# One block for nine phases: entry counted in a semaphore, and three projection parts issued ahead of TensorE's wait

## The chip, the cores and the metric

The kernel runs on one core of a Trainium2 chip. Five engines each run their own instruction stream: TensorE (PE, with its weight loads shown apart as PEld), VectorE (DVE), ScalarE (ACT), GpSimd (POOL) and SyncE (SP, which issues the DMAs). They wait for each other through counting semaphores. The metric is the device time of one execution in microseconds; lower is better.

## What is computed

One hybrid decoder layer on 1024 tokens of width 1024, with 16 learned meta tokens ahead of them: RMSNorm, one wide projection, four heads of HGRN2 and four heads of gated DeltaNet, an output projection, a residual and a last RMSNorm. The reference, cut to what matters here:

```python
u = rmsnorm(h, norm_w)
proj = jnp.einsum('btd,dc->btc', u, w_in)            # 1024 -> 4*512 + 4*512 + 8 columns
hg_q, hg_f, hg_i, hg_z, gd_qkv, gd_z, gd_a, gd_b = jnp.split(proj, ...)
o_hg = causal_mixer(hgrn2_chunk, (q, k, v, logf), S0)              # 4 heads of 128
y_hg = gated_rmsnorm(o_hg, hg_z, hg_norm_w)
qkv = jax.nn.silu(causal_conv(gd_qkv, conv_w))
o_gd = causal_mixer(gdn_chunk, (gq, gk, gv, g, beta), S0g)         # 4 heads of 128
y_gd = gated_rmsnorm(o_gd, gd_z, gdn_norm_w)
out = h + jnp.einsum('btc,cd->btd', concat(y_hg, y_gd), w_out)     # then rmsnorm, meta tokens dropped
```

## The kernel before

**Phases.** The program is a row of nine phases: the front (norms, the first head's DeltaNet projection), and then for each head h a phase `phase_gd(h)`, which prepares DeltaNet's chunk matrices, and a phase `phase_hg(h)`, which runs HGRN2's levels and DeltaNet's recurrence. There are 9 chunks of 128 tokens, in 3 groups of 3. The phases meet at eight borders.

**The projection under it.** All phases carry a part of the wide projection, in fp32 split into a high and a low half: each product is three matmuls (high by high, high by low, low by high). A "weight tile" is 1024 x 128 columns of `w_in`. It comes by DMA into `w_raw`, ACT casts it into `w_high` (`split_high`, L268), POOL subtracts for `w_low` (`split_low`, L276). It is used in three "pieces" of some 350 tokens, and a piece is 8 "parts" of three matmuls each (`project_part`, L258). So a phase has 4 x 3 x 8 = 96 parts, numbered n = 0 to 95, and the tile of the next phase's first pieces is split in the phase ahead. A finished piece lies in one of two PSUM banks (`proj`), from which ACT takes it (`take_piece` L287, `take_gd_front` L301, `take_gd` from L1301). The last phase multiplies the outputs by `w_out` instead (`out_part`, L1113), with 512 columns a matmul.

**Order.** The order on every engine is written by hand. A table `parts` in each phase says how many parts PE issues behind each step of the head's own work; the same table tells ACT and POOL which piece to take there. In `phase_gd` the steps are A1, A2, A3 for each group, "blocks", then for three levels i = 4, 5, 6 the products Y (PE), their copies to SBUF (ACT, L1922, into `gd_xk`), a step B1 of parts, the products Z (PE L2082, out of those copies), a step B2 of parts, and for i < 6 the transposes TM (PE L2080) with their copies (ACT L1932, into `gd_m`). In `phase_hg` a step "lead" of four parts comes first, then for each group the products "gram" 0 to 7: gram 0 needs `hg_k` (DVE L1436), gram m needs two halves of `level_x` for level m - 1, one from POOL (L1231, L1234) and one from DVE (L1449). DVE and POOL go from level to level in turn: DVE extends `f_prefix` (L1458), POOL extends `f_suffix` (L1242), and each needs the other's last.

**Borders.** Every phase is a `nc.Block()` of its own. At its end each engine drains and all five meet in a barrier; then SP clears the phase's semaphores (there are two sets, which take turns) and each engine branches to its part of the next block. Rows of the barrier carry the line of the `with`: L371 (front), L1742 (`phase_gd`), L1046 (`phase_hg`).

**SP's queue in `phase_gd`.** `move_blocks` sends 16 x 16 diagonal blocks to another layout (`blk_k`, L1803), waits until DVE has scored the last group, loads `decay` for the next head, waits for DVE's inversion of the blocks (`blk_solved`), and sends the inverses back (`blk_n` L1810, `blk_m` L1815). DVE and POOL widen them to `gd_n` and `gd_m` (L1820), which the products Y and Z of level 4 need. Behind that SP loads the weight tiles 3 and 4 (L243).

## Time and profile before

| | |
|---|---|
| median of 3 runs | 728.11 us (727.39 to 728.21) |
| profiled execution | 727.87 us |
| span in its trace | 726.2 us (1.7 us lie outside) |
| PE busy | 706.3 us, 97% |
| DVE, POOL, ACT busy | 436.0, 351.9, 304.3 us |
| granted TensorE clock, mean | 0.998 of full speed |

Busy time of PE is the union of its matmuls, whose ends are modelled: a 352-column matmul is shown with 0.32 us, but in a row of them one starts every 0.16 us. So an idle stretch that the trace shows between two matmuls is about 0.16 us shorter than the time that PE lost there. A wait is shown with the instruction that ended it; "PEq" is PE's sequencer, that is, the barrier's own instructions.

### The profile page before, as it was taken

To read this page: it belongs to the slowest core of one execution; us is meant where nothing else is said; L and a number is where in the kernel's file an instruction comes from. 1 tells how busy PE (TensorE), PEld (TensorE's weight loads), DVE (VectorE), ACT (ScalarE), POOL (GpSimd) and SP (SyncE) were. 2 spreads that over 40 slices of the span, in tenths; PEclk is the share of its full clock that TensorE was granted. 3 is DMA by queue.
4 is the path that set the end of the run, shared out by engine and by line. 5 is a ranking of instruction groups with operands and counts; after the bars stand their busy time and mean duration, and the time that the engine had idled before them with its cause. 6 is when DMAs were issued, how large, how long until landed. Compare 5 with 4: busy or idle time off the path is not lost. (4 is left out here: it accounts for less than half of the span.)

```text
span 726.2 us, 13528 instructions
## 1 busy us (share of the span) xinstructions
PE 706.3 (97%) x4858; PEld 678.3 (93%) x4858; DVE 436.0 (60%) x1018; ACT 304.3 (42%) x800; POOL 351.9 (48%) x471
## 2 busy tenths in 40 slices
PE   7999999999999999999999999999999999999995
PEld 7799999999999999999999999999999998888884
DVE  6845356279882472598934634989436257776257
ACT  6644431635544315445444154445442352232333
POOL 5782332257562422376714232767342557756333
PEclk9999999999999999999999999999999999999999
DMA  8355332221213317450639141202244306221004
GB/s 265 35 65 84 29 34 57 50 29 31 36 33 61 53 42 64 21 39 17 40 51 71 40 69 25 35 9 48 51 67 152 86 32 209 68 64 52 30 36 195
DMA packets 63989, 44.93 MB, mean 62 GB/s; under 512 B 17438, under 2 KB 59044, under 8 KB 63924
## 3 DMA queue, kind: packets, MB, share of 16 engines
q1 hardware_dynamic: 63924, 44.07, 33.7%
q8 instruction: 39, 0.64, 0.3%
q14 instruction: 26, 0.21, 0.1%
HBM read 35.82 MB, written 7.65 MB: 60 GB/s over the span
## 5 line engine op out<-in xcount | busy, mean ns | idle before, releaser
L258 PE MATMUL proj<-uTh,w_high 128*128 128x352 f32 (+4 forms) x768 | 261.6, 341 | 2.4 <-PEq L1742 2.4
L258 PE MATMUL proj<-uTh,w_low 128*128 128x352 f32 (+4 forms) x768 | 246.0, 320 | 0.0
L258 PE MATMUL proj<-uTl,w_high 128*128 128x352 f32 (+4 forms) x768 | 245.5, 320 | 0.0
L258 PEld LDWEIGHTS proj<-uTh,w_high 128*128 128x128 f32 x768 | 145.3, 189 | 3.3 <-issue 3.1
L258 PEld LDWEIGHTS proj<-uTl,w_high 128*128 128x128 f32 x768 | 145.3, 189 | 0.0
L258 PEld LDWEIGHTS proj<-uTh,w_low 128*128 128x128 f32 x768 | 144.4, 188 | 0.0
L276 POOL TENSOR_TENSOR w_low<-w_raw,w_high 128x256 fp32r<-128x256 f32 (+1 forms) x54 | 71.7, 1328 | 84.0 <-ACT w_high L268 36.6
L1242 POOL TENSOR_TENSOR f_suffix<-f_suffix,f_prefix 128x192 f32<-128x192 f32 x84 | 55.5, 661 | 27.7 <-DVE f_prefix L1458 21.2
L1662 PEld LDWEIGHTS mix<-level_x 128*128 128x128 f32 x448 | 60.7, 191 | 3.4 <-issue 1.2
L1662 PE MATMUL mix<-level_x 128*128 128x64 f32 x448 | 59.8, 266 | 0.0
L1505 DVE SCALAR_TENSOR_TENSOR conv_out<-conv_in,hg_taps,conv_out 128x352 f32<-128x352 f32 (+2 forms) x81 | 51.7, 638 | 0.5
L1234 POOL TENSOR_TENSOR level_x<-hg_k,f_suffix 128x192 f32<-128x192 f32 (+1 forms) x72 | 45.7, 634 | 9.4 <-PE mix L1662 7.2
L1449 DVE TENSOR_TENSOR level_x<-hg_q,f_prefix 128x192 f32<-128x192 f32 (+1 forms) x84 | 46.2, 550 | 2.5
L1458 DVE TENSOR_TENSOR f_prefix<-f_prefix 128x192 f32<-128x192 f32 x84 | 45.9, 546 | 0.5
L1479 DVE COPY_PREDICATED hg_scores<-mask_st,mix 128x192 f32<-128x192 uint8 (+1 forms) x84 | 33.7, 401 | 17.6 <-PE mix L1662 16.7
L1113 PE MATMUL proj<-uTh,w_high 128*128 128x512 f32 x96 | 41.3, 430 | 0.7 <-PEq L1742 0.7
L1113 PE MATMUL proj<-uTh,w_low 128*128 128x512 f32 x96 | 37.9, 395 | 0.0
L1113 PE MATMUL proj<-uTl,w_high 128*128 128x512 f32 x96 | 37.9, 395 | 0.0
L880 ACT ACTIVATE gd_o<-mix,gd_cc 128x128 f32<-128x128 f32 x32 | 11.7, 366 | 60.5 <-DVE gd_r L870 60.5
L2060 DVE COPY_PREDICATED gd_n<-mask_ts,mix 128x384 f32<-128x384 uint8 (+1 forms) x24 | 13.1, 546 | 39.1 <-PE mix L2082 38.5
L268 ACT CAST w_high<-w_raw 128x1024 fp32r<-128x1024 f32 x27 | 28.2, 1044 | 8.6 <-DMA w_raw<-in_w_in 7.3
L1222 POOL MEMSET f_suffix<- 128x384 f32 x12 | 5.0, 417 | 45.9 <-POOLq L1742 45.6
(308 smaller groups left out, 1397.0 us busy)
## 6 DMA issues: line engine op xcount, KB each, us to landing
w_raw<-in_w_in SPq DMA_DIRECT2D x32, 512.0 KB, 8.3
x_tile<-in_x SPq DMA_DIRECT2D x8, 512.0 KB, 6.7
w_raw<-y_scratch SPq DMA_DIRECT2D x8, 384.0 KB, 4.4
decay<-gamma_scratch SPq DMA_DIRECT2D x4, 576.0 KB, 3.7
landing<-in_w_out SPq DMA_DIRECT2D x4, 512.0 KB, 8.0
landing<-in_x SPq DMA_DIRECT2D x3, 512.0 KB, 6.4
out_y<-landing SPq DMA_DIRECT2D x3, 512.0 KB, 2.6
y_scratch<-gd_y SPq DMA_DIRECT2D x6, 192.0 KB, 1.8
```

The costliest lines, as they stand in the source:

```text
L258: last = pe.matmul(acc[:, 0:tw], w[j % 2][:, k, :], u[:, k, t0:t0 + tw], start=(k == 0 and i == 0), stop=(k == KT - 1 and i == 2))
L268: act.copy(wh[n % 2][:, :, :], raw[(n - 1) % 2][:, :, :]).then_inc(w_high, 1)
L276: last = pool.tensor_tensor(wl[n % 2][:, ks, :], raw[(n - 1) % 2][:, ks, :], wh[n % 2][:, ks, :].bitcast(F32), ALU.subtract)
L1113: last = pe.matmul(pbank[idx % 2][:, :], y[t % 2][:, k, :], wo_half(w, k, half), start=(k == 0 and i == 0), stop=(k == OUT_K - 1 and i == 2))
L1234: pool.tensor_tensor(xv_[:, :, 0, :], kv_[:, :, 0, :], sv_[:, :, 0, :], ALU.mult).then_inc(x_even, 1)
L1242: pool.tensor_tensor(sv_[:, :, 0, :], sv_[:, :, 0, :], pv_[:, :, 1, b - 1:b].broadcast_to([P, GW // (2 * b), b]), ALU.mult).then_inc(suf_d ...
L1449: dve.tensor_tensor(xv_[:, :, 1, :], qv_[:, :, 1, :], pv_[:, :, 1, :], ALU.mult).then_inc(x_odd, 1)
L1458: dve.tensor_tensor(pv_[:, :, 1, :], pv_[:, :, 1, :], pv_[:, :, 0, b - 1:b].broadcast_to([P, GW // (2 * b), b]), ALU.mult).then_inc(pre_do ...
L1479: dve.copy_predicated(acc, msk, src).then_inc(bank_free(plan, ("gram", g, m)), 1)
L1505: dve.scalar_tensor_tensor(out=out_, in0=cin[idx % 3][:, tap:tap + tw], scalar=cw[:, tap, kind:kind + 1], in1=out_, op0=ALU.mult, op1=ALU. ...
L1662: last = pe.matmul(ap[:, i * P // 2:(i + 1) * P // 2], both, halves(both, 1 << (m - 1))[:, :, 1, :], start=True, stop=True)
L2060: dve.copy_predicated(part3(dst[:, gs]), msk.unsqueeze(1).broadcast_to([P, GC - lo, P]), src).then_inc(bank_free(plan, ("Z", i, g)), 1)
```

## The change

- All phases go into one `nc.Block()`, opened at the start (`whole`). The barrier between phases is gone. In its place stands one semaphore, `border`: each engine but PE ends a phase with `leave` (a drain that adds 1), PE adds 1 with the first matmul of its lead-in, and each engine begins a phase with `meet` (it waits for 5 times the number of the phase). SP clears the semaphores of the phase before in its next phase, behind its `meet`.
- PE ends every phase with `lead_in` (ahead of the last phase `out_lead_in`): it waits for the next phase's first weight tile (`w_low`) and for ACT's taking of the piece before the last (`piece_out`), and issues the first 3 of the next phase's 96 parts. Only then comes its `meet`.
- The tables `parts` begin at 3. In `phase_hg` the step "lead" keeps 1 part instead of 4, so all other steps keep their parts. In `phase_gd` all steps keep their number of parts and hold parts numbered 3 higher; the last step, "end", has 2 instead of 5.
- In `phase_gd` (but for the last head) the load of weight tile 3 stands ahead of SP's wait for the inverted blocks. Its cast on ACT (`split_high(act, 4)`) stands behind the Y copies of level 4 and the exponential, and its `split_low` behind POOL's `gd_m`, no longer at the take of piece 8.

```diff
+    whole = ExitStack()
+    block = whole.enter_context(nc.Block())
+    border = ctx.enter_context(nc.semaphore("border", num=SEM_LO + 2 * SEM_HALF))
+    ENGINES, LEAD = 5, 3
+    old = []
+    def meet(eng):
+        if phase[0]:
+            eng.wait_ge(border, ENGINES * phase[0])
+    def leave(eng):
+        eng.drain().then_inc(border, 1)
...
     def end_block():
-        nums = [s.num for s in sems.values()]
-        nc.sync.sem_clear(range(min(nums), max(nums) + 1))
+        old[:] = [s.num for s in sems.values()]
...
+                if met is not None and n == 0 and k == 0 and i == 0:
+                    last.then_inc(met, 1)
...
+    def lead_in(pe, kind, low):
+        pe.wait_ge(w_low, low)
+        pe.wait_ge(piece_out, 4 * len(PIECES) - 1)
+        for n in range(LEAD):
+            project_part(pe, n, kind, met=border)
...
-        parts, at = {}, 0
+        parts, at = {}, LEAD
         for key in steps:
-            n = {"lead": 4, "end": 10}.get(key[0], 4 if key[:2] == ("rec", NG - 1) else 2)
+            n = {"lead": 4 - LEAD, "end": 10}.get(key[0], 4 if key[:2] == ("rec", NG - 1) else 2)
...
-        names, parts, at = [], {}, 0
+        names, parts, at = [], {}, LEAD
...
-                    elif idx in (2, 5) or more and idx == 8:
+                    elif idx in (2, 5):
                         split_high(act, idx // 3 + 2)
...
                 if more:
                     load_decay(sp, h + 1, dec_in)
+                    load_weights(sp, 3, tile_cols("gd", GD_KINDS[0], h + 1))
                 sp.wait_ge(blk_solved, 1)
...
                 if more:
-                    load_weights(sp, 3, tile_cols("gd", GD_KINDS[0], h + 1))
                     load_weights(sp, 4, tile_cols("gd", GD_KINDS[1], h + 1))
...
                         for g in range(NG):
                             expand(pool, M, blk_m, g).then_inc(m_set, 1)
+                    if more:
+                        split_low(pool, 4)
...
                     if more:
                         decay_exp(act, i - BASE, dec_sub, dec_exp)
+                        if i == BASE:
+                            split_high(act, 4)
                     take_hg(act, parts[("B1", i)])
...
                 project(pe, parts[("end",)])
+                if more:
+                    lead_in(pe, "gd", 4)
+                else:
+                    out_lead_in(pe, 4)
```

PE at the border from `phase_gd(0)` to `phase_hg(0)`, before: the last matmuls on 336 tokens are the old phase's, those on 352 the new one's lead, L1658 is gram 0 (of the twelve lead matmuls the first three and the last three stand here).

```order
L258 MATMUL proj<-uTh,w_low 128x336
L1742 UNCONDITIONAL_BRANCH
L1598 UNCONDITIONAL_BRANCH
L258 MATMUL proj<-uTh,w_high 128x352
L258 MATMUL proj<-uTl,w_high 128x352
L258 MATMUL proj<-uTh,w_low 128x352
...
L1658 MATMUL mix<-hg_q,hg_k 128x128 x2
```

The same place in the changed kernel, where L277 is `project_part` and L1721 is gram 0 (of the nine matmuls ahead of the branch the last three stand here).

```order
L277 MATMUL proj<-uTh,w_low 128x336
...
L277 MATMUL proj<-uTh,w_high 128x352
L277 MATMUL proj<-uTl,w_high 128x352
L277 MATMUL proj<-uTh,w_low 128x352
L1660 UNCONDITIONAL_BRANCH
L277 MATMUL proj<-uTh,w_high 128x352
L277 MATMUL proj<-uTl,w_high 128x352
L277 MATMUL proj<-uTh,w_low 128x352
L1721 MATMUL mix<-hg_q,hg_k 128x128 x2
```

Nine of the twelve matmuls moved to the front of the branch, behind which PE now waits; three are left between the wait and gram 0.

ACT in `phase_gd(0)`, from the Y copies of level 4 (L1922) to those of level 5, before: `hg_v` (piece 8) and `hg_z` (piece 9) are takes, L268 is the cast of weight tile 3, L1932 the copies of TM, L330 the exponential of `decay`.

```order
L1922 COPY gd_xk<-mix 128x256
L1922 COPY gd_xk<-mix 128x384 x2
L330 ACT_TABLE_LOAD
L330 ACTIVATE decay<-decay 128x384
L287 ACTIVATE hg_v<-proj 128x336
L268 CAST w_high<-w_raw 128x1024
L1932 COPY gd_m<-mix 128x256
L1932 COPY gd_m<-mix 128x384 x2
L1922 COPY gd_xk<-mix 128x256
L1922 COPY gd_xk<-mix 128x384 x2
L330 ACTIVATE decay<-decay 128x384
L287 ACT_TABLE_LOAD
L287 ACTIVATE hg_z<-proj 128x336
```

The same stretch in the changed kernel (L1993 the Y copies, L376 the exponential, L314 the cast, L2005 the copies of TM, L333 the takes).

```order
L333 ACTIVATE hg_v<-proj 128x336
L1993 COPY gd_xk<-mix 128x256
L1993 COPY gd_xk<-mix 128x384 x2
L376 ACT_TABLE_LOAD
L376 ACTIVATE decay<-decay 128x384
L314 CAST w_high<-w_raw 128x1024
L2005 COPY gd_m<-mix 128x256
L2005 COPY gd_m<-mix 128x384 x2
L333 ACT_TABLE_LOAD
L333 ACTIVATE hg_z<-proj 128x336
L1993 COPY gd_xk<-mix 128x256
```

Piece 8 now stands ahead of level 4's Y copies, and piece 9, with a load of ScalarE's function table, ahead of level 5's.

SP in `phase_gd(0)`, before, between the blocks' way out and the next phase (L315 is the load of `decay`):

```order
L1803 DMA blk_k<-blk_e 8x16x16 x9
L315 DMA decay<-gamma_scratch 128x1152
L1810 DMA blk_n<-blk_inv 128x1x16 x3
L1813 DMA blk_scratch<-blk_invT 72x256
L1810 DMA blk_n<-blk_inv 128x1x16 x6
L1815 DMA blk_m<-blk_scratch 128x9x16
L243 DMA w_raw<-in_w_in 128x8x128 x2
```

And changed (L262 is the weight load):

```order
L1866 DMA blk_k<-blk_e 8x16x16 x9
L361 DMA decay<-gamma_scratch 128x1152
L262 DMA w_raw<-in_w_in 128x8x128
L1874 DMA blk_n<-blk_inv 128x1x16 x3
L1877 DMA blk_scratch<-blk_invT 72x256
L1874 DMA blk_n<-blk_inv 128x1x16 x6
L1879 DMA blk_m<-blk_scratch 128x9x16
L262 DMA w_raw<-in_w_in 128x8x128
```

One of the two weight loads moved ahead of the way back of the blocks.

## Rows read from the trace of the kernel before

**Rows 1.** The page: the span, and PE's busy time, share and instructions.

```profile
span 726.2 us, 13528 instructions
PE 706.3 (97%) x4858; PEld 678.3 (93%) x4858; DVE 436.0 (60%) x1018; ACT 304.3 (42%) x800; POOL 351.9 (48%) x471
```

**Rows 2.** PE's waits: what waited, on what: us in total, times, longest.

```profile
PE proj L258 <- PEq L1742: 2.4, 3, 0.8
PE mix L2080 <- PEq L1046: 2.4, 3, 0.8
PE mix L2080 <- PEq L371: 0.8, 1, 0.8
PE proj L1113 <- PEq L1742: 0.7, 1, 0.7
```

**Rows 3.** Timeline, border to `phase_hg(0)`: start us, us, engine, line, tiles, [idle before].

```profile
149.91 0.32 PE L258 MATMUL proj<-uTh,w_low 128*128 128x336 f32 x1
150.27 0.45 ACT L287 ACTIVATE hg_z<-proj 128x336 f32<-128x336 f32 x1 [3.25 <-PE proj L258]
151.02 0.41 DVE L1423 COPY hg_fcur<-f_ab 128x2 f32<-128x2 f32 x1 [3.85 <-remote]
151.02 0.41 PE L258 MATMUL proj<-uTh,w_high 128*128 128x352 f32 x1 [0.79 <-PEq L1742]
```

**Rows 4.** Barrier row of that border (L1742): ns min/median/max, start us.

```profile
L1742 ACTq DRAIN  x1: 479/479/479, 150.3 to 150.3; - x1
```

**Rows 5.** Timeline, the opening of `phase_hg(0)`: gram 0, gram 5, gram 6 and their inputs.

```profile
151.68 0.48 DVE L1436 TENSOR_SCALAR hg_k<-hg_th,hg_fcur 128x384 f32<-128x384 f32 x1
153.03 0.61 PE L1658 MATMUL mix<-hg_q,hg_k 128*128 128x128 f32 x4
160.65 0.61 DVE L1449 TENSOR_TENSOR level_x<-hg_q,f_prefix 128x128 f32<-128x128 f32 x1
161.41 0.63 PE L1662 MATMUL mix<-level_x 128*128 128x64 f32 x4
163.18 0.32 PE L258 MATMUL proj<-uTh,w_low 128*128 128x352 f32 x1
163.44 0.63 PE L1662 MATMUL mix<-level_x 128*128 128x64 f32 x4
```

**Rows 6.** Windows, levels 1 to 4 there: us, each engine's busy us (instructions), clock.

```profile
154.80:161.90 7.10, 7.10 (x56) 6.99 (x54) 6.05 (x16) 2.30 (x7) 6.44 (x11) 1.00 0.24 30
```

**Rows 7.** Timeline, the last phase: the tightest input of a gram, and gram 4.

```profile
605.44 0.63 DVE L1449 TENSOR_TENSOR level_x<-hg_q,f_prefix 128x128 f32<-128x128 f32 x1
607.44 0.55 PE L1662 MATMUL mix<-level_x 128*128 128x64 f32 x4
```

**Rows 8.** Timeline of `phase_gd(0)`, levels 4 and 5: ACT, and PE's Z of level 5.

```profile
127.90 1.28 ACT L330 ACT_TABLE_LOAD   x1
129.19 0.52 ACT L330 ACTIVATE decay<-decay 128x384 f32<-128x384 f32 x1
132.90 1.11 ACT L1932 COPY gd_m<-mix 128x256 f32<-128x256 f32 x3
133.90 1.00 ACT L1922 COPY gd_xk<-mix 128x256 f32<-128x256 f32 x2
136.28 1.95 PE L2082 MATMUL mix<-gd_xk,gd_m 128*128 128x128 f32 x16
```

**Rows 9.** `phase_gd(0)`: POOL's second cast, SP, DVE's and PE's use of the blocks.

```profile
108.27 2.39 POOL L276 TENSOR_TENSOR w_low<-w_raw,w_high 128x1024 fp32r<-128x1024 f32 x1 [3.06 <-DVE gd_qk L1978]
117.55 1.99 SPq L1810 DMA_DIRECT2D blk_n<-blk_inv  x3
125.26 0.56 DVE L1820 TENSOR_TENSOR gd_n<-blk_n,blk_mask 128x384 f32<-128x384 f32 x1 [1.37 <-DMA blk_n<-blk_inv]
125.41 1.95 PE L2082 MATMUL mix<-gd_n,gd_xv 128*128 128x128 f32 x16
w_raw<-in_w_in SPq DMA_DIRECT2D x32, 512.0 KB, 8.3
```

More of the change, by code:

```diff
@@ new lines, in _ @@
+        early_high(3)
+        first_tap(1)
+        take_gd_front(act, 6, split=False)
+        take_gd_front(act, 7, split=False)
+        for g in range(NG):
+            decay_exp(act, g, dec_sub, dec_exp)
+        conv_end(0)
+        conv_end(1)
+        take_gd_front(act, 8, split=False)
+        early_high(4)
+        first_tap(2)
+        take_gd_front(act, 9, split=False)
+        take_gd_front(act, 10, split=False)
+        conv_end(2)
+        take_gd_front(act, 11, split=False)
+        leave(act)
@@ new lines, in fin_low, with out_part @@
+        def fin_low(pool, which):
+            for f in which:
+                n, t, cnt = FIN[f]
+                pool.wait_ge(y_high, f + 1)
+                pool.tensor_tensor(last_ys(wl, n, t, cnt), last_from(n, t, cnt),
+                                   last_ys(wh, n, t, cnt).bitcast(F32), ALU.subtract).then_inc(y_low, 1)
+        def out_part(pe, n):
+            idx, k = divmod(n, OUT_K)
+            t, half = divmod(idx, 2)
+            if k == 0:
+                if idx >= 2:
+                    pe.wait_ge(piece_out, idx - 1)
+                if t and not half:
+                    pe.wait_ge(w_low, t)
+            last = out_products(pe, n)
+            if k == OUT_K - 1:
+                last.then_inc(piece_done, 1)
@@ new lines, in _ @@
+        @block.gpsimd
+        def _(pool):
+            meet(pool)
+            pool.wait_ge(par, 1)
+            for g in range(NG):
+                scale_rows(pool, g)
+                if g == 1:
+                    split_low(pool, 1)
+            freed(pool, plan, ("qs", NG - 1))
+            pool.tensor_tensor(rr[:, 1, :], ss[:, 1, :], neg_half[:, 0:1].broadcast_to([P, NC]), ALU.pow
+                               ).then_inc(rq_done, 1)
+            for key in order:
+                if key == ("A1", 2):
+                    freed(pool, plan, ("qk", NG - 1))
+                if key == ("blocks", 1):
+                    pool.wait_ge(blk_turned, 1)
+                    if more:
+                        pool.wait_ge(dec_sub, NG)
+                take_low(pool, parts[key])
+                if key == ("blocks", 1):
+                    pool.wait_ge(m_in, 16)
+                    for g in range(NG):
+                        expand(pool, M, blk_m, g).then_inc(m_set, 1)
+                    if more:
+                        split_low(pool, 4)
+            if not more:
+                wo_lows(pool, range(4))
+                y_split_low(pool, 4)
+            leave(pool)
@@ L1919, in _ @@
+                    decay_exp(act, i - BASE, dec_sub, dec_exp)
+                    if i == BASE:
+                        split_high(act, 4)
+                take_hg(act, parts[("B1", i)])
+                if not more and i < LEVELS - 1:
+                    wo_highs(act, ((0, 1), (2, 3, 4))[i - BASE])
+                if i < LEVELS - 1:
                     for g in range(NG):
@@ L2133, in hybrid_layer @@
     phase_hg(HEADS - 1)
+    whole.close()
+    nc.sync.sem_clear(range(min(old), max(old) + 1))
     nc.all_engine_barrier()
```

2587 lines of the change are left out of this document (1282 added, 1305 removed).

## The prediction

> **What bounds the kernel now.** The page comes first: PE is busy for 706.3 of 726.2 us [rows 1], so only what shortens PE's line or its waits can count. PE's waits come next [rows 2]. Inside the phases the list has nothing; it has the eight borders, each with some 0.8 us behind the barrier (three at L1742 with 2.4, three at L1046 with 2.4, one at L371 with 0.8, one ahead of L1113 with 0.7). Then the timeline of one border [rows 3]: PE's last matmul starts at 149.91, and in an unbroken row the next would start 0.16 later, at 150.07. It starts at 151.02. So a border costs **0.95 us**, 0.16 more than the idle time that the trace writes beside it, because the last matmul is shown with its modelled end. The reason lies on ACT: it can take the last piece only when PE has finished it, from 150.27 to 150.72, its drain ends at 150.78 [rows 4], and the barrier needs another 0.24 before DVE and PE start. Eight borders make 8 x 0.95 = 7.6 us, and that is all that this change can win.
>
> A wait list with nothing inside the phases does not mean that PE has room there: the modelled ends reach 0.16 us past the next start and hide short gaps. So I read the matmuls' starts at the opening of the HGRN2 phases, where a head start on PE would be spent first.
>
> **The lead-in.** Nine matmuls of 352 columns at 0.16 us last 1.44 us, so PE comes to its new wait at 150.07 + 1.44 = 151.51. The last of the five counts is ACT's at about 150.8 [rows 3, 4]. PE's wait is met 0.7 us before PE reaches it and costs nothing; the margin would go if ACT's take (0.45) became 0.7 longer. Ahead of the last phase the lead-in is longer (512 columns). The lead-in's own waits are on work done earlier: the piece before the last, and a weight tile that is split well ahead. So PE's 0.95 us are filled at each border. What matters is whether they are kept.
>
> **Four borders into DeltaNet phases.** The next phase begins for everybody with PE's transposes of `xk`, which now start behind the lead-in: 0.48 us later on the clock (1.44 - 0.95 = 0.49), with three parts already done. ACT, POOL and DVE hang on these transposes, and between the steps PE still issues as many parts as before. Nothing gets less cover, only the last step is shorter, by the three parts that now come at the border. I take the whole 4 x 0.95 = **3.8 us**. The bound below is nothing.
>
> **Three borders into HGRN2 phases that carry a projection.** Here the steps keep their parts, so PE comes to everything 0.95 us earlier, while DVE starts only some 0.1 us earlier (the barrier's second hop is gone: about 150.92 instead of 151.02 [rows 3]).
> - Gram 0 needs `hg_k`, which DVE ends at 152.16 [rows 5], so now about 152.06 and with the signal 152.15. PE would be there at 150.07 + 4 x 0.48 = 151.99 (it started at 153.03 before). It loses some 0.15.
> - Grams 1 to 4 had about a microsecond of room and keep some.
> - Gram 5 started at 161.41, and its input from DVE ended at 161.26 (160.65 + 0.61) [rows 5]: a room of 0.15, which is about what a signal takes. Gram 6 already waited: the matmul ahead of it started at 163.18, the next place was 163.34, it started at 163.44. So from gram 5 on PE goes at the pace of DVE and POOL, and these cannot go faster: in the 7.1 us ahead of it POOL is busy for 6.44 and DVE for 6.05 [rows 6], each waiting only for the other. They began 0.1 us earlier, and DVE waited a little for PE in between; I give the chain **0.2 us** in all.
>
> So of 0.95 us PE gives 0.75 back at grams 5 to 7. Later groups have room, so what is left then stays: 3 x 0.2 = **0.6 us**, between 0 (the chain starts no earlier) and 3 x 0.95 = 2.9 (the chain is carried along).
>
> **The border into the last phase.** There each part has 512 columns, PE takes longer from gram to gram, and the tightest input I found is ready at 606.07 (605.44 + 0.63) for a gram at 607.44 [rows 7]: 1.4 us of room for 0.9 (its idle time is 0.7 [rows 2], and its last matmuls have only 272 columns). I take all **0.9 us**.
>
> **The moved takes on ACT.** The table of parts starts at 3, so in the DeltaNet phases pieces end three parts earlier in the row of steps, and piece 9 is now taken ahead of level 5's Y copies. It needs another function table than the exponential before it. In the trace a table load is 1.28 us and the next function starts 0.01 us behind it (127.90 + 1.28, then 129.19) [rows 8]. Even if the copies of TM ended no earlier than now, at 134.01 (132.90 + 1.11), the Y copies would start at 134.01 + 1.28 + 0.45 (the take [rows 3]) = 135.74 instead of 133.90. Two of them take 1.00 together, the first, on two chunks of three, less than half, so it ends by 136.2, and PE wants it at 136.28; the other two follow at 0.5 us, PE's three groups of Z (4, 6 and 6 of 16 matmuls in 1.95) at 0.5 and 0.7 [rows 8]. In fact TM's copies come earlier, since the cast of tile 3, which held them up, waits for its load no more. Cost: nothing; by the later bound hardly 0.1 us is to spare, so the other end is 0.5 us in each of three phases if the copies slip. The number of table loads stays the same.
>
> The Trainium skill, ScalarE: Activation LUTs, section "What ACT_TABLE_LOAD costs", speaks against this: it gives about 1283 ns for the load and about 1380 ns of drain, 2.66 us for each switch. The trace agrees with the first figure and shows nothing of the second. By the page the Y copies would begin 1.4 us later still, by the trace they don't; what that would come to is the second rival.
>
> **SP's queue.** Weight tile 3 is now issued once POOL's second cast has freed its buffer, at 110.66 (108.27 + 2.39) [rows 9], behind `decay`. It takes about 8.3 us to land, so until 119 or so. The way back of the blocks starts at 117.55, three small transfers in 1.99 us and six more and two larger ones behind, so until 124 or so; the first may queue behind the load's last packets for a microsecond. DVE's third widening, the one that PE is nearest to, runs 125.26 to 125.82 and waits for the last transfers, issued some 4 us behind the load's end; PE's product begins with the first group at 125.41 and gets to the third about 1 us later. Cost: nothing. The gain of the earlier load is on ACT and not on PE's path.
>
> **The sum.** 3.8 + 0.6 + 0.9 = 5.3 us off the profiled execution's 727.87 us gives 722.6. The median of the runs shown is 0.24 above that execution; between the two I predict **722.7 us**.
>
> **Rivals.**
> 1. *All eight borders are kept.* If DVE and POOL in the HGRN2 phases are held by PE more than I read (a busy engine may also be a slowed one), the opening moves along: 727.9 - 7.6 = 720.3 us. For it: DVE waits for PE's grams here and there. Against it: gram 6 waits already, and POOL's 6.44 of 7.1 us.
> 2. *The table load holds up Z.* If a switch from the exponential cost twice its row (2 x 1.28), the first Y copy would end at 136.2 + 1.28 = 137.5, 1.2 us behind the Z that wants it. Three DeltaNet phases have the exponential, so 3.6 us are lost of the 5.3: 722.7 + 3.6 = 726.3 us. Half of that slip gives 724.5. For it: hardly any room by the later bound. Against it: the exponential at 129.19 sits right behind its load [rows 8]. The Trainium skill's 2.66 us for a switch would come to about this time.
> 3. *The wait is only moved.* If the count of a border came more than 1.44 us behind PE's last matmul (a branch on ACT or POOL ahead of the drain, a slow drain), PE would stand behind its lead-in as it stands now behind its phase, and the HGRN2 openings would give the rest back: 727 to 728 us, no change. Against it: all engines but ACT are at the barrier long before, and ACT's drain ended 0.06 us behind its last instruction.
> 4. *Slower: the weight load blocks the blocks.* If tile 3's 512 KB are still in the rings when the small transfers are issued, all nine land behind them. With the whole load ahead (8.3 us) less about 1 us of PE's room, PE would stand some 7 us before level 4 in each of three phases: 21 us, less the 5.3 won, makes 722.7 + 21 = 744 us. It decides from the point at which the load lands later than about 123. Against it: it is issued 7 us ahead of the blocks.
>
> **How the numbers follow.** My forecast (with the HGRN2 openings anywhere from 0 to 0.4 us each, so 722 to 723.5) has 0.55, rival 1 and what lies toward it 0.17, rival 2 and its halves 0.17, rival 3 0.07, rival 4 0.04. The range from 720.2 to 725.2 holds the forecast, rival 1 and the half slips; rival 2 in full, 3 and 4 are left out. About 0.2% (1.5 us) is what a measurement of this kernel can tell from no change. Faster by more: the forecast, rivals 1 and most of 2, 0.89; within it 0.07; slower 0.04.
>
> **What the changed profile would show.** PE's waits should have no row of a barrier. At each border the matmuls should run on at 0.16 us with ACT's last take beside them. In the HGRN2 phases a wait of some 0.7 us should appear at grams 5 to 7, on `level_x`, and PE should leave gram 7 only some 0.2 us ahead of where the border alone puts it; if it doesn't, the first rival is right. Z of level 5 should follow its parts without a gap, or the second is. The first widening of `blk_n` should end no more than a microsecond later than before, counted from the phase's start. I am wrong altogether if PE shows a gap behind its lead-in.

## The result, and the profile after

The changed kernel takes **722.53 us** (median of 4 runs, 722.36 to 722.64) against 728.06 us (median of 4, 727.39 to 728.21) for the kernel before: 5.5 us less, a ratio of 0.9922 with a 95% interval of 0.9908 to 0.9937. The prediction was 722.7 us. The profiled execution is 722.45 us with a span of 720.5 us, 5.7 us less than before [rows 1].

The span and the busy time of each engine:

```profile
span 720.5 us, 13477 instructions
PE 706.0 (98%) x4858; PEld 678.3 (94%) x4858; DVE 442.9 (61%) x1018; ACT 304.9 (42%) x800; POOL 352.1 (49%) x471
```

PE's work is the same (706.0 against 706.3 us), so all of the gain is idle time. PE's waits in full (what waited, on what, us in total, times, longest):

```profile
PE mix L837 <- DMA prm_rows<-in_gdn_norm_w: 2.9, 1, 2.9
PE mix L834 <- POOL tri L496: 2.0, 1, 2.0
PE mix L845 <- DVE u_part L693: 1.4, 3, 0.8
PE mix L1725 <- DVE level_x L1510: 0.8, 3, 0.3
```

The first three belong to the kernel's start, ahead of all borders. The four barrier rows of [rows 2] are gone. One row is new: a gram (L1725) waits for DVE's `level_x` once in each of the three HGRN2 phases that carry a projection.

The timeline of the border into `phase_hg(0)`, to be held against [rows 3]:

```profile
148.86 0.32 PE L277 MATMUL proj<-uTh,w_low 128*128 128x336 f32 x1
149.01 0.32 PE L277 MATMUL proj<-uTh,w_high 128*128 128x352 f32 x1
149.21 0.45 ACT L333 ACTIVATE hg_z<-proj 128x336 f32<-128x336 f32 x1 [3.30 <-PE proj L277]
149.73 0.47 DVE L1484 COPY hg_fcur<-f_ab 128x2 f32<-128x2 f32 x1 [2.19 <-ACTq L209]
150.47 0.32 PE L277 MATMUL proj<-uTh,w_high 128*128 128x352 f32 x1
150.98 0.71 PE L1721 MATMUL mix<-hg_q,hg_k 128*128 128x128 f32 x4
```

The first matmul of the new phase (352 columns) starts 0.15 us behind the last one of the old (336), while ACT takes the last piece beside it. DVE starts when the last count has come, at 149.73. PE gets to its own wait after nine matmuls, at 150.47, 0.74 us behind that, and runs on.

The opening of `phase_hg(0)`, to be held against [rows 5]: DVE's `hg_k` and its `level_x` of level 4, and on PE the recurrence's solve (L903), gram 5 and gram 6:

```profile
150.45 0.48 DVE L1497 TENSOR_SCALAR hg_k<-hg_th,hg_fcur 128x384 f32<-128x384 f32 x1
153.37 0.49 PE L903 MATMUL mix<-gd_r,gd_m 128*128 128x128 f32 x2
159.42 0.62 DVE L1510 TENSOR_TENSOR level_x<-hg_q,f_prefix 128x128 f32<-128x128 f32 x1
160.18 0.63 PE L1725 MATMUL mix<-level_x 128*128 128x64 f32 x4 [0.25 <-DVE level_x L1510]
162.21 0.63 PE L1725 MATMUL mix<-level_x 128*128 128x64 f32 x4
```

From the start of `hg_k` to the start of that `level_x` it is 8.97 us, as before (160.65 - 151.68 [rows 5]). So DVE and POOL do not follow PE: their chain has its own length. Gram 6 stands 13.35 us behind the old phase's last matmul (162.21 - 148.86), before 13.53 (163.44 - 149.91 [rows 3, 5]). Of the border's microsecond 0.18 us is left.

`phase_gd(0)`, ACT from the cast to level 5's Y copies and PE's Z of level 5 (L2159), to be held against [rows 8]:

```profile
129.94 1.03 ACT L314 CAST w_high<-w_raw 128x1024 fp32r<-128x1024 f32 x1
132.97 1.19 ACT L2005 COPY gd_m<-mix 128x256 f32<-128x256 f32 x3 [2.00 <-PE mix L2157]
134.17 1.28 ACT L333 ACT_TABLE_LOAD   x1
135.47 0.45 ACT L333 ACTIVATE hg_z<-proj 128x336 f32<-128x336 f32 x1
135.81 1.13 ACT L1993 COPY gd_xk<-mix 128x256 f32<-128x256 f32 x3
136.66 1.05 PE L2159 MATMUL mix<-gd_xk,gd_m 128*128 128x128 f32 x8
```

The table load and the take stand ahead of the Y copies, the take starts 0.02 us behind its load, and Z runs without a wait.

To see each border by itself, PE's line is cut into stretches: from the start of the last projection matmul of one phase to that of the next (a lead-in belongs to the phase that it leads into), so that every stretch holds the same 288 projection matmuls and what lies between them; the last one runs to PE's last matmul. In us, from the profiled executions:

| stretch | before | changed | e1 | e2 | e9 |
|---|---|---|---|---|---|
| `phase_gd(0)` | 67.83 | 66.81 | 67.65 | 67.21 | 67.81 |
| `phase_hg(0)` | 80.58 | 80.39 | 80.41 | 80.39 | 80.33 |
| `phase_gd(1)` | 67.84 | 66.84 | 67.66 | 67.21 | 66.81 |
| `phase_hg(1)` | 80.57 | 80.40 | 80.29 | 80.29 | 80.33 |
| `phase_gd(2)` | 67.83 | 66.84 | 67.64 | 67.21 | 66.81 |
| `phase_hg(2)` | 80.50 | 80.40 | 80.42 | 80.39 | 80.33 |
| `phase_gd(3)` | 67.83 | 66.80 | 67.65 | 67.11 | 66.77 |
| last phase | 123.54 | 122.55 | 123.35 | 122.61 | 122.55 |

The last three columns are experiments that follow. The changed kernel profiled again (e5) gives each stretch of its column to 0.08 us, while its runs differ by several tenths; so small differences are read here. A DeltaNet stretch is 1.0 us shorter than before, an HGRN2 stretch 0.1 to 0.2, the last one 1.0.

### The profile page after: what moved, and what is told of

Read it like the earlier page. It is cut to its first block, busy times and chain, and to the rows that moved or that the text cites. A ratio compares the mean times of both kernels' runs of the same rounds, so it can differ in the third digit from the quotient of the medians.

```text
span 720.5 us, 13477 instructions
## 1 busy us (share of the span) xinstructions
PE 706.0 (98%) x4858; PEld 678.3 (94%) x4858; DVE 442.9 (61%) x1018; ACT 304.9 (42%) x800; POOL 352.1 (49%) x471
## 4 chain that ended last, share of the span: by engine, by line
PE 92%; DVE 3%; POOL 2%; issue 1%; ACT 1%; DMA 0%; SPq 0%; DVEq 0%; POOLq 0%; ACTq 0%
PE proj L277 48%; PE proj L296 9%; PE mix L2159 8%; PE mix L1725 6%; PE mix L1756 3%; PE mix L2157 3%; PE mix L1707 2%; PE mix L845 1%; PE mix L909 1%; PE mix L894 1%; PE mix L1701 1%; PE mix L903 1%; PE mix L829 1%; PE mix L1697 1%; PE mix L911 1%
## 5 line engine op out<-in xcount | busy, mean ns | idle before, releaser
L277 PE MATMUL proj<-uTh,w_high 128*128 128x352 f32 (+4 forms) x768 | 260.9, 340 | 0.0
L277 PE MATMUL proj<-uTh,w_low 128*128 128x352 f32 (+4 forms) x768 | 245.7, 320 | 0.0
L277 PE MATMUL proj<-uTl,w_high 128*128 128x352 f32 (+4 forms) x768 | 245.2, 319 | 0.0
L277 PEld LDWEIGHTS proj<-uTh,w_high 128*128 128x128 f32 x768 | 145.1, 189 | 0.2
L277 PEld LDWEIGHTS proj<-uTl,w_high 128*128 128x128 f32 x768 | 145.0, 189 | 0.0
L277 PEld LDWEIGHTS proj<-uTh,w_low 128*128 128x128 f32 x768 | 144.2, 188 | 0.0
L1725 PEld LDWEIGHTS mix<-level_x 128*128 128x128 f32 x448 | 60.5, 191 | 4.8 <-issue 2.8
L1725 PE MATMUL mix<-level_x 128*128 128x64 f32 x448 | 59.8, 266 | 0.8 <-DVE level_x L1510 0.8
L1519 DVE TENSOR_TENSOR f_prefix<-f_prefix 128x192 f32<-128x192 f32 x84 | 47.6, 567 | 2.3 <-POOL f_suffix L1299 2.0
L314 ACT CAST w_high<-w_raw 128x1024 fp32r<-128x1024 f32 x27 | 28.2, 1045 | 0.8 <-SPq L1219 0.8
```

The costliest lines, as they stand in the source:

```text
L277: last = pe.matmul(acc[:, 0:tw], w[j % 2][:, k, :], u[:, k, t0:t0 + tw], start=(k == 0 and i == 0), stop=(k == KT - 1 and i == 2))
L314: act.copy(wh[n % 2][:, :, :], raw[(n - 1) % 2][:, :, :]).then_inc(w_high, 1)
L1519: dve.tensor_tensor(pv_[:, :, 1, :], pv_[:, :, 1, :], pv_[:, :, 0, b - 1:b].broadcast_to([P, GW // (2 * b), b]), ALU.mult).then_inc(pre_do ...
L1725: last = pe.matmul(ap[:, i * P // 2:(i + 1) * P // 2], both, halves(both, 1 << (m - 1))[:, :, 1, :], start=True, stop=True)
```

## The experiments

The theory: a border is ACT's take and drain, which a lead-in covers and a cheaper signal does not; what PE gains is kept ahead of DeltaNet phases, and spent again at the opening of HGRN2 phases, on a chain of DVE and POOL that does not start with PE. The rivals that these runs test: the barrier itself was the cost; the lead-in helps at all eight borders alike; the moves of loads and casts were not needed. Medians are given; each group of runs was timed beside the kernel before on its own chip (728.27 for e1 to e4, 728.83 for e5 to e8, 728.10 for e9 to e11). The spans of the kernel before have medians of 726.4 to 726.6 us on all three, so most of the 0.7 us between these medians lies outside the span; ratios of different groups carry them, and across groups the stretches are compared.

### e1: the counts alone

No lead-in; the DeltaNet phase's load and casts as before.

```diff
-    ENGINES, LEAD = 5, 3
+    ENGINES, LEAD = 5, 0
     def lead_in(pe, kind, low):
+        if not LEAD:
+            return leave(pe)
...
```

> One block with counted borders and nothing else: no lead-in, PE drains and adds its count like the others, weight load and casts of the DeltaNet phase as in the kernel before. My theory: the 0.95 us of a border are nearly all ACT's take of the last piece and its drain, which the count does not shorten; only the barrier's second hop goes, 0.24 us (DVE's first operation of the phase stands 0.87 us behind the start of PE's last matmul in the changed kernel, 1.11 before). Eight times 0.24 is 1.9 us: 726.2 us, 725.9 to 726.8. Rival: the barrier itself is most of the cost; then this kernel has nearly the whole gain, 722.5 to 723.5 us.

Measured: 726.42 us, ratio 0.9975 (0.9965 to 0.9986), 1.85 us less than before. The same border, PE's last matmul of the old phase and the first two of the new:

```profile
149.18 0.32 PE L277 MATMUL proj<-uTh,w_low 128*128 128x336 f32 x1
150.07 0.43 PE L277 MATMUL proj<-uTh,w_high 128*128 128x352 f32 x1 [0.57 <-ACTq L209]
150.34 0.32 PE L277 MATMUL proj<-uTl,w_high 128*128 128x352 f32 x1
```

From start to start it is 0.89 us, before 1.11 [rows 3]: the count saves 0.22. The barrier was not the cost, the take in front of it was. The second matmul comes 0.27 us behind the first instead of 0.16: standing still costs PE a further 0.1 us at this border, which the prediction had not counted. (At a border into a DeltaNet phase, where 128-column transposes follow, it is 0.16 instead of 0.11.) The table shows both halves of the theory: into HGRN2 phases the counts alone save as much as the whole change, into DeltaNet phases only 0.2 of the 1.0 us.

### e2: a lead-in of one part

```diff
-    ENGINES, LEAD = 5, 3
+    ENGINES, LEAD = 5, 1
```

> The changed kernel with a lead-in of one part (0.48 us of PE) instead of three. My theory: the last count stands some 0.87 us behind the start of PE's last matmul, so PE reaches its wait at 0.16 + 0.48 = 0.64 and loses 0.23 to 0.3 at each border; into the HGRN2 phases that is loss that grams 0 to 7 would have taken anyway, so only the five other borders lose: 722.5 + 5 x 0.25 = 723.8 us, 723.3 to 724.4. Rival: the gain goes in proportion to the lead (the counts come as late as 1.4 us); then 0.95 us less are saved at each of five borders: 722.5 + 4.8 = 727.3 us.

Measured: 724.29 us, ratio 0.9944 (0.9931 to 0.9956). PE at the border, the last matmul ahead of its wait and the first behind:

```profile
149.67 0.32 PE L277 MATMUL proj<-uTh,w_low 128*128 128x352 f32 x1
150.09 0.43 PE L277 MATMUL proj<-uTh,w_high 128*128 128x352 f32 x1
```

0.42 us from start to start: 0.26 lost, and the 0.1 of the restart. In the table the DeltaNet stretches are 0.3 to 0.4 us longer than in the changed kernel, the HGRN2 stretches are not, and the last one is only 0.06 longer: its one part of three 512-column matmuls covers nearly all. Together that is 1.5 us; by the medians it is 1.8 (724.29 - 722.53). So the last count comes where the theory has it, and the rival of a gain in proportion to the lead falls.

### e3: load and casts of weight tile 3 where they were

```diff
                 if more:
                     load_decay(sp, h + 1, dec_in)
-                    load_weights(sp, 3, tile_cols("gd", GD_KINDS[0], h + 1))
...
                 if more:
+                    load_weights(sp, 3, tile_cols("gd", GD_KINDS[0], h + 1))
                     load_weights(sp, 4, tile_cols("gd", GD_KINDS[1], h + 1))
...
-                elif idx in (2, 5):
+                elif idx in (2, 5) or more and idx == 8:
                     split_high(act, idx // 3 + 2)
...
-                if idx in (2, 5):
+                if idx in (2, 5) or more and idx == 8:
                     split_low(pool, idx // 3 + 2)
...
-                    if more:
-                        split_low(pool, 4)
...
-                    if i == BASE:
-                        split_high(act, 4)
```

> The changed kernel with its lead-in of three parts, but the load of weight tile 3 behind the blocks and its two casts at the take of piece 8 again, as in the kernel before. My theory: the take of piece 8 now stands ahead of level 4's Y copies on ACT, and the cast behind it waits for a load that ends at about 132.3 us in the first DeltaNet phase; the Y copies start at 133.4 instead of 126.4, and PE's Z of level 4 at some 134 instead of 128.9. Three phases with 5 us each: 738 us, 735 to 741. Rival: Z has room for it or the load comes sooner, so that the move of load and casts was not needed: 722.5 to 724 us.

Measured: 753.49 us, ratio 1.0346 (1.0330 to 1.0362). The direction was right, the size was not. ACT's cast in `phase_gd(0)`, POOL's cast and its `gd_m`, PE's Z of level 4, and PE's wait over the whole run:

```profile
133.13 1.04 ACT L314 CAST w_high<-w_raw 128x1024 fp32r<-128x1024 f32 x1 [7.54 <-DMA w_raw<-in_w_in]
134.26 2.34 POOL L322 TENSOR_TENSOR w_low<-w_raw,w_high 128x1024 fp32r<-128x1024 f32 x1 [10.45 <-ACT w_high L314]
136.56 2.42 POOL L1883 TENSOR_TENSOR gd_m<-blk_m,blk_mask 128x384 f32<-128x384 f32 x3
137.44 3.79 PE L2155 MATMUL mix<-gd_xk,gd_m 128*128 128x128 f32 x16 [7.67 <-POOL gd_m L1883]
PE mix L2155 <- POOL gd_m L1883: 24.4, 3, 8.6
```

ACT is held where it was expected (133.13). But the take of piece 8 lies on POOL's queue too, ahead of `gd_m`: POOL stands before its cast for ACT's, and Z waits for `gd_m`, not for the Y copies, 24.4 us in three phases. And Z's sixteen matmuls then take 3.79 us instead of 1.95 [rows 8]. The window of Z (us, busy us of PE, PEld, DVE, ACT, POOL with instructions, granted clock, DMA share, GB/s):

```profile
137.44:141.20 3.76, 3.76 (x17) 3.76 (x18) 1.02 (x2) 0.00 (x0) 1.54 (x2) 0.50 0.00 0
```

PE stood still for 7.67 us, and then the granted clock over Z was 0.50, that is the lower of its two levels (1.2 and 2.4 GHz); in `phase_gd(0)` of the kernel before it was 1.00 over such a Z. So this wait cost 1.8 us more. The stretch of `phase_gd(0)` is 77.94 us, 11.1 more than in the changed kernel.

### e4: the clears off DVE

The head of the HGRN2 phase clears three tiles on DVE, between `hg_k` and the first extension of `f_prefix`. Here POOL and ACT clear them.

```diff
-            for a in A:
-                dve.memset(a[:, :, :], 0.0)
-            dve.memset(S[:, :], 0.0).then_inc(init, 1)
+            if not more:
...
                 pool.memset(suf[:, :], 1.0).then_inc(suf_init, 1)
+                if more and g == 0:
+                    pool.memset(A[0][:, :, :], 0.0).then_inc(init, 1)
...
                 split_high(act, 1)
+                act.activation(A[1]..., hq[:, 0:GW], ACT.Copy, scale=0.0).then_inc(clear, 1)
+                act.activation(S[:, :], hq[:, 0:P], ACT.Copy, scale=0.0).then_inc(clear, 1)
...
```

> The changed kernel, in the three HGRN2 phases with a projection: the clearing of hg_scores and hg_state (0.78 + 0.17 us of DVE at the phase's opening) is taken off DVE; POOL clears the first score tile behind its first fill, ACT the second one and the state behind its cast. My theory: the chain of DVE and POOL sets gram 5 and 7 and the solve at L903, and it starts late because DVE's first extension of f_prefix stands behind these clears (POOL waits 0.75 us for it at 153.66). Started up to 0.75 us earlier, the stalls of 0.22, 0.42 and 0.14 us go: 3 x 0.7 = 2.1 us off 722.5, so 720.4 us, 719.9 to 721.2. Rival: POOL, back to back from 154.6 to 163.07, is bound by itself or by PE's grams and does not follow: 722.3 to 722.7 us.

Measured: 721.75 us, ratio 0.9910 (0.9896 to 0.9923); the span of the profiled execution is 719.1 us, 1.4 less than that of the changed kernel. The medians differ by 0.8 us and the intervals of the ratios overlap; the HGRN2 stretches are 79.92, 79.92 and 79.85 us, 0.5 shorter each, 1.5 together. A gain, but not the 2.1 us expected. DVE's `hg_k`, its first extension of `f_prefix`, POOL's half of `level_x` beside that, DVE's `level_x` of level 4, and gram 5:

```profile
150.56 0.48 DVE L1501 TENSOR_SCALAR hg_k<-hg_th,hg_fcur 128x384 f32<-128x384 f32 x1
152.53 0.71 DVE L1523 TENSOR_TENSOR f_prefix<-f_prefix 128x192 f32<-128x192 f32 x1
152.50 0.52 POOL L1293 TENSOR_TENSOR level_x<-hg_k,f_suffix 128x128 f32<-128x128 f32 x1
159.06 0.62 DVE L1514 TENSOR_TENSOR level_x<-hg_q,f_prefix 128x128 f32<-128x128 f32 x1
159.82 0.63 PE L1732 MATMUL mix<-level_x 128*128 128x64 f32 x4
```

`hg_k` to `level_x` is 8.50 us instead of 8.97. The start came forward by more, but the first extension, which took 0.35 us in the changed kernel, where POOL stood idle, now takes 0.71 beside POOL. What the chain lost in length (0.47), PE's stretch lost too.

### e5, e6: the early load undone

e5 is the changed kernel again, for comparison on one chip. e6 loads weight tile 3 behind the blocks, with the casts where the change puts them.

```diff
                     load_decay(sp, h + 1, dec_in)
-                    load_weights(sp, 3, tile_cols("gd", GD_KINDS[0], h + 1))
...
                 if more:
+                    load_weights(sp, 3, tile_cols("gd", GD_KINDS[0], h + 1))
                     load_weights(sp, 4, tile_cols("gd", GD_KINDS[1], h + 1))
```

> The changed kernel itself, beside the three others of this call and the kernel before, so that differences of a few tenths of a microsecond are compared on one chip: 722.5 us, 722.2 to 723.0; 5.3 to 5.7 us under the kernel before.

> The changed kernel, but weight tile 3 of the DeltaNet phase is loaded behind the blocks again; its cast stays behind the block copies. My theory: in the first DeltaNet phase the load lands at 133.1 us, the cast (1.03) ends at 134.15 instead of 130.97, the copies of TM, the table load, the take and the first Y copy of level 5 follow it (each where it stands now, 1.2 us later), so Z of level 5 loses 0.6 to 1.0 us against 136.66: 3 x 0.8 = 2.4 us over the changed kernel, 724.9 us (724.2 to 725.7). Rival: the Y copies have more room than I read and the early load wins nothing: within 0.4 us of the changed kernel, 722.5 us.

Measured: e5 722.42 us, ratio 0.9911 (0.9898 to 0.9925); e6 724.41 us, ratio 0.9937 (0.9925 to 0.9950), 2.0 us more. In e6's third DeltaNet phase, ACT's cast and PE's Z of level 5:

```profile
428.14 1.04 ACT L314 CAST w_high<-w_raw 128x1024 fp32r<-128x1024 f32 x1 [3.23 <-DMA w_raw<-in_w_in]
432.39 1.80 PE L2159 MATMUL mix<-gd_xk,gd_m 128*128 128x128 f32 x14 [0.69 <-ACT gd_xk L1993]
```

With the load late, Z waits for the Y copies, 0.7 us here and 0.3 in the second phase; in the first, where the same load landed 1.4 us sooner in the phase, it does not. The stretches of the second and third are 67.34 and 67.73 us, 0.5 and 0.9 longer than in e5. So the room at Z is small, as the prediction's later bound had it, and the early load is worth 1.5 us in this execution, 2.0 by the medians.

### e7: POOL's casts spread

```diff
-                    if more and 2 <= i <= LOW_PARTS + 1:
+                    if more and g and 2 <= i <= LOW_PARTS + 1:
                         split_low(pool, g + 1, i - 2)
+                    if more and not g and i in (0, 3, 4, 5):
+                        split_low(pool, 1, (0, 3, 4, 5).index(i))
```

> The changed kernel, in the three HGRN2 phases with a projection: POOL's four parts of w_low in the first group stand behind levels 0, 3, 4, 5 instead of 2, 3, 4, 5. My theory: the chain of DVE and POOL sets grams 5 to 7, POOL's part at level 2 (0.73 us) is on it, while behind level 0 POOL idles 0.75 us; the stalls of 0.42 at gram 5 and 0.14 at gram 7 go, 3 x 0.55 = 1.65 us: 720.9 us, 720.5 to 721.5. Rival: DVE alone sets gram 5 (its f_prefix, a convolution step of 0.77 and level_x stand in a row ahead of it), POOL's place in it does not matter: 722.5 us, 722.1 to 722.9.

Measured: 721.44 us, ratio 0.9901 (0.9887 to 0.9914), 1.0 us less than e5 by the medians. The HGRN2 stretches (80.16, 80.18 and 80.18 us) are 0.1 to 0.2 shorter than in e5, where 0.55 was expected. DVE's extension at level 3 with POOL's half of `level_x` beside it, and then the start and the level 4 `level_x` of the chain:

```profile
156.15 0.36 DVE L1521 TENSOR_TENSOR f_prefix<-f_prefix 128x192 f32<-128x192 f32 x1 [0.22 <-POOL f_suffix L1299]
156.19 0.63 POOL L1291 TENSOR_TENSOR level_x<-hg_k,f_suffix 128x128 f32<-128x128 f32 x1
150.29 0.48 DVE L1499 TENSOR_SCALAR hg_k<-hg_th,hg_fcur 128x384 f32<-128x384 f32 x1
159.04 0.61 DVE L1512 TENSOR_TENSOR level_x<-hg_q,f_prefix 128x128 f32<-128x128 f32 x1
```

The chain is 8.75 us long, 0.22 shorter. POOL's place in it matters, so the rival (DVE alone) falls; but the part of the cast that now stands behind level 0 takes back half of the gain. Counted from `hg_k`, `level_x` of level 3 starts 0.22 us earlier than in the changed kernel (156.61 - 150.29, there 156.99 - 150.45), and that of level 1 starts 0.23 us later (153.69 - 150.29, there 153.62 - 150.45). In the changed kernel the extension at level 3 ran beside a part of the cast and took 0.80 us:

```profile
155.94 0.73 POOL L322 TENSOR_TENSOR w_low<-w_raw,w_high 128x256 fp32r<-128x256 f32 x1
156.08 0.80 DVE L1519 TENSOR_TENSOR f_prefix<-f_prefix 128x192 f32<-128x192 f32 x1 [0.19 <-POOL f_suffix L1299]
```

### e8: convolution steps behind the next level

e4, and in the first group DVE does each convolution step behind the next `level_x`.

```diff
                     level(g, i)
+                    if more and g == 0 and i:
+                        follow(steps.index(("gram", g, i - 1)))
...
-                    follow(steps.index(("gram", g, i)))
+                    if not (more and g == 0) or i == LEVELS - 1:
+                        follow(steps.index(("gram", g, i)))
```

> The kernel with the clears off DVE, and beside that, in the first group of the three HGRN2 phases, each convolution step on DVE stands behind the next level's level_x instead of ahead of it. My theory: with the clears gone gram 5 still lost 0.24 us, and its last input was DVE's level_x, which stood behind a convolution step of 0.78; with that behind it the rest of the stalls at grams 5 to 7 goes, 0.3 us a phase more than the clears alone gave (0.5): 3 x 0.8 = 2.4 us under the changed kernel, 720.1 us (719.7 to 720.7). Rival: POOL's halves of level_x end as late as DVE's, so only the clears' 1.5 us are there: 721.0 us, 720.8 to 721.5.

Measured: 722.67 us, ratio 0.9912 (0.9898 to 0.9925): neither. No gram of the first group waits any more, yet the time is that of the changed kernel. PE's waits and the place in `phase_hg(0)`:

```profile
PE mix L894 <- DVE gd_o L955: 1.4, 3, 0.5
163.89 0.49 PE L894 MATMUL mix<-gd_state,gd_kT 128*128 128x128 f32 x2 [0.47 <-DVE gd_o L955]
```

PE now stands at the recurrence's next product (L894), which needs what DVE does at L948 and L955. The order on DVE moved the wait, it did not shorten it. That DVE as a whole is full there is argued, not shown: in the 4 us up to 164 it is busy for 3.59, and POOL for 3.71. The stretches of `phase_hg(0)` and `phase_hg(1)` are 80.42 and 80.40 us, as in the changed kernel, that of `phase_hg(2)` is 79.91. (About 1.2 us of the profiled execution's span, not of the median, is another matter, told below.)

### e9: no lead-in into HGRN2 phases

The three borders into the HGRN2 phases with a projection have the count alone; the other five keep their lead-in.

```diff
-        parts, at = {}, LEAD
+        lead = 0 if more else LEAD
+        parts, at = {}, lead
...
                 if more:
-                    lead_in(pe, "gd", 4)
+                    leave(pe)
```

> The changed kernel without the lead-in at the three borders into HGRN2 phases that carry a projection: there PE drains, counts and waits, and the lead keeps its four parts; all else as changed. My theory: at these borders the lead-in wins next to nothing over the count alone, because PE gives the time back at grams 5 to 7; PE's gap returns (0.73 us and 0.1 of restart at each border), the stalls of the opening (0.22, 0.42, 0.1 and 0.14) shrink by as much: 0 to 0.25 us a border, 722.9 us (722.4 to 723.4). Rival: the HGRN2 openings do keep what the lead-in fills: 3 x 0.8 = 2.4 us, 724.9 us or more.

Measured: 723.06 us, ratio 0.9930 (0.9916 to 0.9943), 0.5 to 0.6 us more than the changed kernel. PE's wait at these borders is back:

```profile
PE proj L277 <- ACTq L209: 1.7, 3, 0.6
```

and in its place the wait on `level_x` is gone from the list. 0.73 + 0.1 us of PE at each of three borders are 2.5 us of idle time, and they cost some 0.6 us by the medians. In the trace they cost nothing: the three HGRN2 stretches, which begin with these gaps, are 80.33 us each, no longer than in the changed kernel. The whole extra microsecond of this execution lies in `phase_gd(0)` (67.81 against 66.81 us), ahead of the first of these borders; it is told below. The rival that the lead-in helps at all eight borders alike falls here.

### e10, e11: clears and casts together

e4 together with e7's spread (behind levels 0, 3, 4, 5), and e4 with POOL's parts behind levels 3, 4, 5, 6. On top of e4's edit, e11 (e10 has (0, 3, 4, 5) in its place):

```diff
-                    if more and 2 <= i <= LOW_PARTS + 1:
+                    if more and g and 2 <= i <= LOW_PARTS + 1:
                         split_low(pool, g + 1, i - 2)
+                    if more and not g and i in (3, 4, 5, 6):
+                        split_low(pool, 1, (3, 4, 5, 6).index(i))
```

> The kernel with the clears off DVE, and POOL's parts of w_low in the first group behind levels 0, 3, 4, 5. My theory: the two shorten the same chain of DVE and POOL, but with the clears gone POOL has no longer 0.75 us of idle time behind level 0 (0.29 is left), so they add up only in part: stalls at gram 5 gone, of 0.1 at grams 6 and 7 left; 3 x 0.65 = 2.0 us under the changed kernel, 720.5 us (720.0 to 721.2). Rival: the part behind level 0 undoes what the clears gave: 721.4 us as with the spread casts alone.

> The kernel with the clears off DVE, and POOL's parts of w_low in the first group behind levels 3, 4, 5, 6. My theory: nothing of the casts stands ahead of gram 4, one part ahead of gram 5, and the start is 0.36 us earlier, so the stalls at L903, L894 and grams 5 to 7 (together 1.0 us) nearly go: 3 x 0.9 = 2.7 us under the changed kernel, 719.8 us (719.4 to 720.7). Rival: the last part stands ahead of hg_kf, whose transposes PE reaches at 166.46 with hg_kf ready at 165.23, and makes a new wait there, or DVE's own work bounds the opening: 720.5 to 721.5 us.

Measured: e10 720.85 us, ratio 0.9902 (0.9889 to 0.9916); e11 720.71 us, ratio 0.9898 (0.9885 to 0.9912). By its median e10 came as expected, but the trace does not bear out the theory: its chain is 8.49 us long and its HGRN2 stretches are 79.92, 79.86 and 79.86 us, what e4 has without the spread (8.50; 79.92, 79.92, 79.85). So the spread added nothing to the clears here.

e11 lies just above its theory's range and inside its rival's. Its chain is shorter still, 8.08 us:

```profile
150.06 0.48 DVE L1503 TENSOR_SCALAR hg_k<-hg_th,hg_fcur 128x384 f32<-128x384 f32 x1
158.14 0.62 DVE L1516 TENSOR_TENSOR level_x<-hg_q,f_prefix 128x128 f32<-128x128 f32 x1
```

PE does not keep all of it: the HGRN2 stretches are 79.90, 79.43 and 79.89 us. In the first and the third PE gives 0.3 us back at a gram of the second group, where DVE's `level_x` takes 0.84 us; in the second phase the same instruction takes 0.36, and nothing is given back. DVE's `level_x` in `phase_hg(0)`, and in `phase_hg(1)`:

```profile
170.02 0.84 DVE L1516 TENSOR_TENSOR level_x<-hg_q,f_prefix 128x192 f32<-128x192 f32 x1
316.23 0.36 DVE L1516 TENSOR_TENSOR level_x<-hg_q,f_prefix 128x192 f32<-128x192 f32 x1
```

By the medians both versions are 1.6 to 1.8 us under the changed kernel, with overlapping intervals of their ratios; by the HGRN2 stretches e10 is about 1.5 and e11 about 1.9 under it. With that reservation e11 is the fastest version measured here.

## Why the prediction was right, step by step

The time came out within 0.2 us, and the terms came out much as predicted; some errors lie inside them. The errors in its three terms (0.25 and 0.09 us too little, 0.13 too much) partly cancel, which is luck.

- **The lead-in and its margin.** Predicted: the count comes 0.7 us ahead of PE's wait. Measured: DVE, which waits for the same count, starts 0.74 us ahead of the place where PE reaches its wait (149.73 and 150.47). Right. e2 shows the other side: one part is too short by 0.26 us.
- **Four DeltaNet borders, 3.8 us.** Measured: the four DeltaNet stretches are 1.03, 1.00, 0.99 and 1.03 us shorter, together 4.05. The 0.95 was a little low. Standing still also cost PE some 0.03 us at the next matmul (before, the first transpose started at 83.20 and the second at 83.33, where 0.11 is usual); what the rest is stays open.
- **Three HGRN2 borders, 0.6 us.** Measured: 0.19, 0.17 and 0.11 us shorter, together 0.47 (0.56 in e5). The size holds, and the reason was tested: `hg_k` to `level_x` lasts 8.97 us in both kernels; gram 7 stands 15.77 us behind the old phase's last matmul before (165.68 - 149.91), 15.59 now (164.45 - 148.86), and 15.58 with the counts alone (164.76 - 149.18 in e1); without a lead-in there (e9) the stretches get no longer. So what is kept here comes from the counts, and not from the lead-in. One step was mis-sized: DVE starts 0.24 us earlier against PE, not 0.1 (149.73 - 148.86 = 0.87, before 151.02 - 149.91 = 1.11). The 0.2 in all was right because gram 5 had hardly any room.
- **Where it is given back.** Predicted: 0.75 us at grams 5 to 7 and 0.15 at gram 0. Measured, from PE's starts against those of the kernel before, each counted from the old phase's last matmul: PE is 1.03 us ahead at the last matmul of the lead, 0.89 behind gram 0, 0.59 behind the solve L903 (153.37), and 0.17 from gram 5 on. So it gives back 0.14, 0.30 and 0.42. Gram 6 waits as it did before (it starts 0.25 us behind the matmul ahead of it, before 0.26 [rows 5]). The sum is right, the places are not quite: DVE's `gd_r` ahead of L903 hangs on the same late start. I had looked at the grams alone. The profile writes only 0.25 of gram 5's 0.42, since modelled ends hide 0.16.
- **The last phase, 0.9 us.** Measured: 0.99, and it is kept to PE's last matmul (718.60 - 595.06 before, 713.07 - 590.52 now). Right.
- **The table load ahead of level 5's Y copies.** Predicted: copies by 135.74 at the latest, Z just met. Measured: 135.81 in a phase that started 0.4 later, no wait. TM's copies came no earlier on the clock (132.97, before 132.90). The cast had held them up, but by a quarter of a microsecond only: they start 0.42 us behind PE's TM product now (132.55) and started 0.68 behind it before (132.22), and now that product sets them. So the later bound happened to be the time. The rival's drain behind a load is not there: `hg_z` starts 0.02 us behind its load, and of the trace's 16 loads 15 are followed as closely. The Trainium skill, ScalarE: Activation LUTs, section "What ACT_TABLE_LOAD costs", has a further 1.4 us there; this trace disagrees.
- **SP's queue.** DVE's third widening starts 42.08 us behind the phase's first transposes (125.69 - 83.61), before 42.06 (125.26 - 83.20 [rows 9]): the early load does not disturb the blocks. The first widening, which the prediction named, ends 39.43 us behind them (123.04 - 83.61), before 39.44 (122.64 - 83.20). Rival 4 has no mark in the trace.

Changed kernel, DVE's third widening:

```profile
125.69 0.56 DVE L1884 TENSOR_TENSOR gd_n<-blk_n,blk_mask 128x384 f32<-128x384 f32 x1 [1.38 <-DMA blk_n<-blk_inv]
```

- **The sum.** 4.05 + 0.47 + 0.99 = 5.5 us, predicted 5.3. A further 0.15 us of the span, unforeseen, lies behind PE's last matmul: 726.16 - 718.60 = 7.56 us before, 720.48 - 713.07 = 7.41 now. In the experiments this end lasts 7.39 to 7.58 us, so it may be scatter.

What the prediction missed altogether shows in e3 alone: it named ACT as the engine that a late tile 3 holds up. POOL's queue, where the same take stands ahead of `gd_m`, is the costlier one.

## What to carry to other kernels

A barrier between phases cost here what the slowest engine did behind the work that all others had finished; cover such a border with independent work of the next phase, of the length of that step and little more. What an engine wins at a border is only kept where the engines that feed it start from it; where they have a chain of their own, measure that chain from its first instruction, and shorten the chain first. When work is re-cut into other pieces, follow each trigger that hangs on a piece through every engine's queue, not only through that of the engine that seemed tight.

## What the runs showed of the hardware

- An instruction on DVE can take twice as long beside one on POOL: the extension of `f_prefix` on 128 x 192 at level 3 took 0.80 us in the changed kernel beside a part of the cast, and 0.36 us in e7 beside POOL's half of `level_x`. It does not depend on POOL's instruction alone: in e4 an extension of the same size took 0.71 us beside the same kind of half, which had started 0.03 us ahead of it, while in e7 it started 0.04 us behind. In e11 one and the same `level_x` took 0.84 us in `phase_hg(0)` and 0.36 in `phase_hg(1)`, with the same instruction on POOL started 0.3 us ahead of it both times. So what decides stays open.
- The way out of the blocks has two lengths. In the profiled executions of e3, e8 and e9 DVE's first use of `blk_k` in the first DeltaNet phase came about 1.5 us later than in the others, with the early load and without it, and PE then waited for `gd_n` for 0.7 to 0.9 us. The changed kernel, and e9:

```profile
111.27 0.17 DVE L2069 COPY blk_inv<-blk_k 72x8 f32<-72x8 f32 x1 [2.69 <-DMA blk_k<-blk_e]
113.11 0.17 DVE L2070 COPY blk_inv<-blk_k 72x8 f32<-72x8 f32 x1 [4.14 <-DMA blk_k<-blk_e]
```

In the other three DeltaNet phases of these executions it was 2.7 us, as everywhere else. It may be a part of the microsecond or so by which runs of one kernel differ; what causes it stays open. Another part is the front: its last projection matmul started at 82.05 us in the changed kernel and at 82.60 in e5, which is the same kernel.
